# A layer's first norm: the token factor moved from the projections' input to their outputs, and its first loads reordered

### What is the reference?

```python
def rms_norm(x, g):
    xf = x.astype(jnp.float32)
    y = xf * lax.rsqrt(jnp.mean(xf * xf, axis=-1, keepdims=True) + EPS)
    return (y * g.astype(jnp.float32)).astype(x.dtype)
...
        h = rms_norm(x, norm_mix[i])                  # (1, 512, 1024)
        proj = (h @ w_in[i]).astype(f32)              # 1024 x 3840
        qa, ka, va, qb, fb, ib, gb, qc, kc, vc = jnp.split(proj, split_at, axis=-1)
        ya = dilated_attention(qa, ka, va, bias_a)    # softmax attention, 6 heads of 64
        yb = hgrn2(qb, fb, ib, gb, lb_all[i], ...)    # gated recurrence: silu(q), sigmoid(f), rms_norm(o) * silu(g)
        yc = moba_attention(qc, kc, vc, bias_c)       # block-sparse softmax attention, 6 heads of 64
        mix = jnp.concatenate([ya, yb, yc], axis=-1).astype(x.dtype)
        x = x + mix @ w_out[i]
        # then: x += GatedMLP(conv(up(rms_norm(x)))); x += sigmoid(rms_norm(x) @ w_pg) * (p @ w_pe); rms_norm(x)
```

### Which lines change?

- r no longer goes into `h`. ScalarE makes `h_hi` from the transposed `x` in PSUM times the gain, VectorE makes `h_lo` from the same bank. `h_full` and its scaling steps are gone.
- r is worked out while the first unit runs, and TensorE spreads it within that unit. It goes onto the outputs: VectorE multiplies the gates of the recurrence ("z", before the sigmoids) and the keys into SBUF tiles that ScalarE then reads; the values (four evictions instead of two), the queries and the rows of "bq" and "bg" get it as a scale of an eviction that was there.
- Unit 0 is loaded, rounded and split in two halves; the `w_lo` of the first half is VectorE's. Units 1 and 2 are queued right behind it, ahead of the small tables. The transposes of the small tables move from unit 0 to unit 2.

```diff
+        r_wide = values[:, 2:4, 2 * PAIR:3 * PAIR]
+        key_rows = (values[:, 0:2, 2 * PAIR:3 * PAIR], values[:, 0:4, FAR:FAR + P])
...
-            eng.wait_ge(whi_ready, u + 1)
+            eng.wait_ge(whi_ready, 1 if u == 0 and cols.start == 0 else u + 2)
...
+            for half, done in ((0, first_in), (1, raw_full[raw_slot(0)])):
+                ((matrix, _, _, c0, cols),) = UNITS[0][2]
+                k0, nk = half * KT // 2, KT // 2
+                sp.dma_start(raw_of(0).rearrange("p (k c) -> p k c", c=cols)[:, k0:k0 + nk, :],
+                             a[matrix][0][k0 * P:(k0 + nk) * P, c0:c0 + cols].rearrange("(k p) c -> p k c", p=P)).then_inc(done, 16)
+            load_unit(1)
+            load_unit(2)
...
-            load_unit(0)
...
-            load_unit(1)
-            load_unit(2)
...
-                    pe.wait_ge(lo_pool, 1)
+                    pe.wait_ge(lo_dve, 1)
...
-                    if u == 0 and b == 1 and k == 4:
+                    if u == 0 and b == 1 and k == 6:
+                        spread_r()
+                    if u == 2 and place == 0:
...
+            def spread_r():
+                pe.wait_ge(rows_rooted, 1)
+                for t in range(TT):
+                    pe.matmul(banks[7][:, t * P:(t + 1) * P], r_rows[:, t:t + 1].to_broadcast([P, P]), ident, start=True, stop=True)
+                pe.matmul(banks[5][0:TOK, 0:1], ident[:, OWN_AT:P], r_rows[:, TT - 1:TT], start=True, stop=True).then_inc(r_spread, 1)
...
-            pe.wait_ge(rows_rooted, 1)
-            for t in range(TT):
-                mm = pe.matmul(banks[1][:, t * P:(t + 1) * P], stat[:, 2, t:t + 1].to_broadcast([P, P]), ident, start=True, stop=True)
-            mm.then_inc(r_spread, 1)
...
+            def split_first(half):
+                act.wait_ge(*((first_in, 16) if half == 0 else (raw_full[raw_slot(0)], 16)))
+                cols = slice(half * UNIT // 2, (half + 1) * UNIT // 2)
+                act.activation(hi_of(0)[:, cols], raw_of(0)[:, cols], ACT.Copy).then_inc(whi_ready, 1)
+            def start_h(k):
+                act.wait_ge(x_turned, k + 1)
+                act.activation(h_hi[:, k, :, :], x_bank(k)[:, :].rearrange("p (t q) -> p t q", t=TT), ACT.Copy,
+                               scale=gain_cols[:, k:k + 1]).then_inc(h_hi_ready, 1)
...
-                        act.activation(forget[:, h, :], banks[first + b][:, :], ACT.Sigmoid)
-                        ins = act.activation(b_keys[:, h, :], banks[first + b][:, :], ACT.Sigmoid, scale=-1.0)
+                        act.wait_ge(z_scaled, h + 1)
+                        act.activation(b_keys[:, h, :], forget[:, h, :], ACT.Sigmoid, scale=-1.0)
+                        ins = act.activation(forget[:, h, :], forget[:, h, :], ACT.Sigmoid)
...
-                    act.activation(values[:, 0:2, i:i + PAIR], banks[first][:, :].rearrange("p (t c) -> p t c", t=2), ACT.Copy)
-                    act.activation(values[:, 2:4, i:i + PAIR], banks[first + 1][:, :].rearrange("p (t c) -> p t c", t=2), ACT.Copy)\
-                       .then_inc(taken_act, 1)
+                    if i == 2 * PAIR:
+                        wait_taken(act, FRONT - 4)
+                    for t in range(TT):
+                        ins = act.activation(values[:, t, i:i + PAIR], banks[first + t // 2][:, t % 2 * PAIR:(t % 2 + 1) * PAIR], ACT.Copy,
+                                             scale=r_rows[:, t:t + 1])
+                    ins.then_inc(taken_act, 1)
...
+                        act.wait_ge(k_scaled, pair + 1)
+                        key = key_rows[pair % 2]
                         for head in range(2):
                             rows = half_of(head)
-                            ins = act.activation(keys[rows, pair % (PAIRS // 2), head, :], bank[rows, :], ACT.Copy)
+                            ins = act.activation(as_blocks(keys[rows, pair % (PAIRS // 2), head, :], key), key[rows, :, :], ACT.Copy)
...
-            split_hi(0)
-            for k in range(KT):
-                act.wait_ge(h_scaled, k + 1)
-                act.activation(h_hi[:, k, :, :], h_full[:, k % 3, :].rearrange("p (t q) -> p t q", t=TT), ACT.Copy).then_inc(h_hi_ready, 1)
-                if k == 2:
-                    split_hi(1)
-            act.wait_ge(small_turned, 2)
-            act.activation(conv_cols[:, :, :], small[:, 0:8 * FT].rearrange("p (c b) -> p c b", c=4), ACT.Copy).then_inc(small_kept, 1)
-            for c in range(PLE // P):
-                ins = act.activation(p_x[:, c, 0:OWN], small[:, 256 + c * OWN:256 + (c + 1) * OWN], ACT.Copy)
-            ins.then_inc(p_hi_kept, 1)
+                if t == 0:
+                    act.wait_ge(small_turned, 1)
+                    act.activation(gain_cols[:, :], banks[0][:, 0:3 * KT], ACT.Copy).then_inc(small_kept, 1)
+                    act.wait_ge(small_kept, 1)
+            start_h(0)
+            split_first(0)
+            start_h(1)
+            start_h(2)
+            split_first(1)
+            for k in range(3, X_BANKS):
+                start_h(k)
+            split_hi(1)
+            for k in range(X_BANKS, KT):
...
+                    dve.wait_ge(unit_done, u + 1)
+                    dve.wait_ge(taken_dve, taken_count(u) - 1)
+                    for pair, bank in key_pairs(u):
+                        key = key_rows[pair % 2]
+                        dve.tensor_tensor(key, as_blocks(bank[:, :], key), r_across(key), ALU.mult).then_inc(k_scaled, 1)
                     for pair, bank in key_pairs(u):
                         dve.wait_ge(keys_hi_kept, pair + 1)
+                        key = key_rows[pair % 2]
                         for head in range(2):
                             rows, k = half_of(head), keys[:, pair % (PAIRS // 2), head, :]
-                            ins = dve.tensor_tensor(k[half_of(1 - head), :], bank[rows, :], k[rows, :].bitcast(F32), ALU.subtract)
+                            ins = dve.tensor_tensor(as_blocks(k[half_of(1 - head), :], key), key[rows, :, :],
+                                                    as_blocks(k[rows, :], key).bitcast(F32), ALU.subtract)
...
+            def rest_of_h(k):
+                dve.wait_ge(h_hi_ready, k + 1)
+                dve.scalar_tensor_tensor(out=h_lo[:, k, :, :], in0=x_bank(k)[:, :].rearrange("p (t q) -> p t q", t=TT),
+                                         scalar=gain_cols[:, k:k + 1], in1=h_hi[:, k, :, :].bitcast(F32),
+                                         op0=ALU.mult, op1=ALU.subtract).then_inc(h_lo_ready, 1)
+            rest_of_h(0)
+            split_lo(dve, 0, slice(0, UNIT // 2), lo_dve)
+            for k in range(1, X_BANKS):
+                rest_of_h(k)
             dve.wait_ge(rows_squared, TT)
...
-            root(stat[:, 2, :], stat[:, 1, :], stat[:, 3, :], stat_bits[:, :], rows_rooted)
+            root(r_rows[:, :], stat[:, 1, :], stat[:, 3, :], stat_bits[:, :], rows_rooted)
+            for k in range(X_BANKS, KT):
+                rest_of_h(k)
             dve.wait_ge(r_spread, 1)
-            dve.tensor_copy(r_wide[:, :], banks[1][:, :]).then_inc(r_kept, 1)
-            dve.wait_ge(r_kept, 1)
-            dve.wait_ge(small_kept, 1)
-            def scale_h(k):
-                dve.wait_ge(x_turned, k + 1)
-                if k >= 3:
-                    dve.wait_ge(h_lo_ready, k - 2)
-                dve.scalar_tensor_tensor(out=h_full[:, k % 3, :], in0=x_bank(k)[:, :], scalar=gain_cols[:, k:k + 1], in1=r_wide[:, :],
-                                         op0=ALU.mult, op1=ALU.mult).then_inc(h_scaled, 1)
-            scale_h(0)
-            for k in range(KT):
-                if k + 1 < KT:
-                    scale_h(k + 1)
-                dve.wait_ge(h_hi_ready, k + 1)
-                dve.tensor_tensor(h_lo[:, k, :, :], h_full[:, k % 3, :].rearrange("p (t q) -> p t q", t=TT), h_hi[:, k, :, :].bitcast(F32),
-                                  ALU.subtract).then_inc(h_lo_ready, 1)
-            dve.wait_ge(p_hi_kept, 1)
-            dve.tensor_tensor(p_x[:, :, OWN:2 * OWN], small[:, 256:256 + PLE // P * OWN].rearrange("p (c q) -> p c q", q=OWN),
-                              p_x[:, :, 0:OWN].bitcast(F32), ALU.subtract).then_inc(p_kept, 1)
+            dve.tensor_copy(r_wide, banks[7][:, :].rearrange("p (b c) -> p b c", b=2)).then_inc(r_kept, 1)
+            dve.tensor_copy(r_own[:, 0:1], banks[5][0:TOK, 0:1]).then_inc(r_kept, 1)
+            dve.tensor_scalar(r_own[:, 1:2], banks[5][0:TOK, 0:1], -SCALE, None, ALU.mult).then_inc(r_kept, 1)
...
+                if u and kind_of(u - 1) == "z":
+                    i, first = UNITS[u - 1][1], banks_of(u - 1)
+                    dve.wait_ge(unit_done, u)
+                    if i == 0:
+                        dve.wait_ge(r_kept, 3)
+                    for b in range(2):
+                        dve.tensor_tensor(as_blocks(forget[:, 2 * i + b, :], r_wide), as_blocks(banks[first + b][:, :], r_wide), r_wide,
```

(108 more changed lines are left out.)

### What does the profiler show before the change?

One profiled execution on the slowest core, in us unless ns is written; L12 is line 12 of the kernel. 1 busy time (PEld: TensorE's weight loads), 2 busy tenths in 40 slices (PEclk: granted clock), 3 DMA queues, 4 the chain that ended last, 5 costly groups with the idle time before them and its releaser, 6 DMA issues.

```text
span 347.4 us, 5221 instructions; the slowest of 8 cores (342.6 to 347.4 us)
## 1 busy us (share of the span) xinstructions
PE 290.1 (84%) x2001; PEld 250.3 (72%) x2001; DVE 229.6 (66%) x363; ACT 188.0 (54%) x276; POOL 180.5 (52%) x112
## 2 busy tenths in 40 slices
PE   1649999999999966998999987889998998776870
PEld 1536888988899933688789986878888896544650
DVE  0299454663851322348312369999999999999995
ACT  2462716144810403647360487778887888874622
POOL 0065001999930008007703284578868877999821
PEclk9858999999999995799999999899999999999986
DMA  6995363826300178846206989699999999992001
GB/s 189 273 273 179 114 212 103 244 54 190 120 3 2 27 179 257 261 84 183 69 2 192 322 256 322 206 286 294 279 288 287 369 349 302 332 324 106 2 0 30
DMA packets 57389, 65.72 MB, mean 189 GB/s; under 512 B 2041, under 2 KB 47489, under 8 KB 57365
## 3 DMA queue, kind: packets, MB, share of 16 engines
q1 hardware_dynamic: 57149, 65.28, 62.7%
q10 hardware_dynamic: 216, 0.11, 0.1%
HBM read 65.09 MB, written 0.29 MB: 188 GB/s over the span
## 4 chain that ended last, share of the span: by engine, by line
DVE 40%; PE 39%; DMA 8%; ACT 5%; issue 5%; SPq 1%; POOL 0%; DVEq 0%; ACTq 0%; POOLq 0%
PE bank L665 32%; DVE w_lo L447 15%; DVE w_lo_more L447 8%; DVE conv_y L1137 5%; DMA bias<-bias_table 4%; DMA raw_ring<-in_w_in 4%; DVE h_parts L1294 3%; ACT w_hi L881 3%; DVE up_rows L1180 3%; PE bank L561 2%; PE bank L619 1%; PE bank L601 1%; DVE act_x L1185 1%; PE bank L607 1%; PE bank L600 1%
## 5 line engine op out<-in xcount | busy, mean ns | idle before, releaser
L447 DVE TENSOR_TENSOR w_lo<-raw_ring,w_hi 128x2048 fp32r<-128x2048 f32 (+4 forms) x23 | 49.3, 2142 | 31.3 <-ACT w_hi L881 31.3
L665 PE MATMUL bank<-w_hi,h_parts 128*128 128x256 f32 (+2 forms) x368 | 67.1, 283 | 0.3 <-DVE keys L1122 0.2
L665 PE MATMUL bank<-h_parts,w_hi 128*128 128x512 f32 x160 | 55.4, 430 | 5.5 <-DVE h_parts L1294 5.5
L447 POOL TENSOR_TENSOR w_lo<-raw_ring,w_hi 128x1024 fp32r<-128x1024 f32 (+3 forms) x16 | 35.4, 2217 | 46.1 <-ACT w_hi L881 46.0
L665 PEld LDWEIGHTS bank<-w_hi,h_parts 128*128 128x128 f32 (+1 forms) x368 | 52.5, 174 | 2.7 <-issue 2.2
L665 PE MATMUL bank<-w_lo,h_parts 128*128 128x256 f32 (+2 forms) x184 | 50.4, 277 | 0.0
L881 ACT ACTIVATE w_hi<-raw_ring 128x2048 fp32r<-128x2048 f32 (+1 forms) x25 | 46.9, 1878 | 4.1 <-DMA raw_ring<-in_w_in 4.0
L1465 POOL TENSOR_TENSOR bias<-bias,b_keys 66x512 f32<-66x512 f32 x12 | 18.2, 1547 | 52.3 <-DMA bias<-bias_table 52.3
L665 PEld LDWEIGHTS bank<-h_parts,w_hi 128*128 128x128 f32 x160 | 30.9, 204 | 13.9 <-POOL w_lo L447 5.1
L665 PE MATMUL bank<-h_parts,w_lo 128*128 128x512 f32 x80 | 33.3, 416 | 0.0
L665 PEld LDWEIGHTS bank<-w_lo,h_parts 128*128 128x128 f32 (+1 forms) x184 | 32.0, 174 | 0.0
(11 more groups left out here) (207 smaller groups left out, 721.8 us busy)
## 6 DMA issues: line engine op xcount, KB each, us to landing
raw_ring<-in_w_in SPq DMA_DIRECT2D x11, 1024.0 KB, 6.6
raw_more<-in_w_up SPq DMA_DIRECT2D x9, 1024.0 KB, 7.2
raw_ring<-in_w_up SPq DMA_DIRECT2D x8, 1024.0 KB, 9.9
raw_late<-in_w_up SPq DMA_DIRECT2D x5, 1024.0 KB, 7.6
raw_late<-in_w_down SPq DMA_DIRECT2D x4, 1024.0 KB, 10.4
raw_more<-in_w_down SPq DMA_DIRECT2D x4, 1024.0 KB, 10.5
raw_ring<-in_w_out SPq DMA_DIRECT2D x3, 1024.0 KB, 13.4
raw_ring<-in_w_pg SPq DMA_DIRECT2D x3, 1024.0 KB, 9.3
```

What stands on the lines that cost most here:

```text
L447: eng.tensor_tensor(lo_of(u)[:, cols], raw_of(u)[:, cols], hi_of(u)[:, cols].bitcast(F32), ALU.subtract).then_inc(done, 1)
L665: mm = pe.matmul(dst, *((x, w) if weights_move else (w, x)), start=first and n == 0, stop=last and n == 2)
```

### How long did it take before?

| | before |
|---|---|
| time, median of 2 runs | 349.83 us (349.55 to 350.11) |
| the profiled execution: its time, and its span on the slowest core | 349.19 us, 347.4 us |
| spans of the eight cores | 342.6 to 347.4 us |
| TensorE (PE) busy | 290.1 us (84%) |
| VectorE (DVE) busy | 229.6 us (66%) |
| ScalarE (ACT) busy | 188.0 us (54%) |
| GpSimd (POOL) busy | 180.5 us (52%) |
| TensorE busy in 0 to 22.2 us, 22.2 to 36, 36 to 120 | 7.07 us, 13.09 us, 83.02 us of 84 |
| granted TensorE clock in 22.2 to 36 us, 36 to 120 | 0.79, 1.00 |

### What did the forecast say?

The prediction took loads and serial preparation of h to bound the start, then TensorE to 115 us. It summed -6.4 + 1 + 1.5 + 1 to about -3 us: likeliest 346.5 us, range 342.8 to 350.0.

### What happened to the run time?

Slower: a run takes 0.56% more time than it did.

The changed kernel takes 351.7 us (median of 22 runs), the kernel before 349.04 us (median of 21). Leaving out the slow runs (of the changed kernel the seven above 352.9 us, of the kernel before those of 362 us and more), the ratio is 1.0056 (95% interval 1.003 to 1.0083): slower by about 2 us, where the two medians differ by 2.7. The profiled execution took 349.91 us, with spans of 341.9 to 348.1 us on the eight cores.

What follows compares the result with a forecast made beforehand.

Steps and rivals of the forecast that it cites:

- the detour of gates and keys through VectorE: Output steps: VectorE multiplies z gates and keys before ScalarE reads them; give-backs of 1 us (gates), 1.5 and 1 us (keys).
- The start: Before the first products: they start near 16.3 us instead of 22.18; unit 0 is done near 32.5, 6.4 us won.
- That the win reaches the end if nothing gives it back: TensorE nearly always busy from first products to 115 us, so time won before them should reach the end.
- The gates: Before unit 2: unit 0's z is late because VectorE does r and a w_lo first; about 1 us given back.
- The keys: Key steps: rests read SBUF on both sides beside GpSimd; 1.5 us given back at the first keys, 1 at the last.
- The forecast's strongest rival: Key and gate steps and rests stretch beside GpSimd, six units each lose 1.5 us; 352.5 us, no separate chance given.
- That the late stages eat the gain: Rival theory from the experiments: win lost behind the projections, in stages VectorE and the clock rule; no chance given.

### Why the forecast of a small win was wrong

The forecast was 346.5 us, 3 us faster; measured was 0.56% slower, about 2 us. It priced the detour of gates and keys through VectorE at 3.5 us (1 and 2.5). The detour cost 7.2: with gates and keys taken straight from PSUM (r left out of them) the ratio to the kernel before falls from 1.0056 to 0.9849.

**The main cause** is that the keys go through VectorE before ScalarE can split them. With the keys alone taken straight from PSUM the changed kernel takes 0.9884 of the time before, where the change takes 1.0056: the difference is 1.72% of 349 us, 6.0 us, where the forecast had 2.5.

**The start: right in size.** The forecast said first products near 16.3 us instead of 22.18, unit 0 done near 32.5 instead of 38.9, 6.4 us won. In the medians of the eight cores the first product starts at 16.7 instead of 22.2 us, and unit 1 at 31.4 instead of 38.7, 7.3 us earlier. One step on the way came later than said: ScalarE was to be free for h at about 13.1 us, and on the slowest core its first step on h starts at 14.92.

**That the win reaches the end if nothing gives it back: right for most of it.** With gates and keys straight from PSUM the kernel takes 342.98 us against 348.61, and of 7.2 us won at unit 1 the medians show 5.3 at the end. The later stages alone do not take it.

**The gates: too small.** The forecast gave 1 us back for the late gates of unit 0. On all eight cores TensorE waits 1.7 to 1.8 us ahead of unit 2; on the slowest VectorE is in a `w_lo` until 34.2 us when the gates of unit 0 have been in PSUM since 32.7. With the gates alone straight from PSUM the ratio falls from 1.0056 to 0.9986, 2.4 us. This overlaps with the keys: both together are worth 7.2 us, not 8.4.

**The keys: the step that failed.** The forecast gave 2.5 us for them in all, 1.5 at the first keys and 1 at the last, because VectorE's rests would read SBUF on both sides while GpSimd is at work. It said that ScalarE would begin behind VectorE's multiplication, 0.7 us for each bank, but put no price on the order: VectorE is in other work when the bank is done, and three engines then follow one another. TensorE is done with the keys, VectorE first finishes a `w_lo` of 2.63 us, multiplies for 0.68, ScalarE splits for 1.27, VectorE takes the rests for 1.56, and only then are the banks free for the unit after next. From the end of unit 7 to that point the changed kernel takes 5.1 us (86.95 to 92.04). The kernel before took 2.8: unit 7 ended at 89.25 us by its chain, ScalarE split from 89.44, and the rests ended at 92.05:

```profile
89.44 1.19 ACT L917 ACTIVATE keys<-bank 64x512 fp32r<-64x512 f32 x2
```

```profile
86.84 2.74 DVE L447 TENSOR_TENSOR w_lo<-raw_ring,w_hi 128x2048 fp32r<-128x2048 f32 x1 [0.37 <-ACT w_hi L881]
90.66 1.39 DVE L1122 TENSOR_TENSOR keys<-bank,keys 64x512 fp32r<-64x512 f32 x2 [1.07 <-ACT keys L917]
```

The unit between them keeps TensorE busy for 2.9 us; 2.8 is hidden behind it, 5.1 is not, and TensorE stands idle for 2.1 to 2.4 us. With VectorE's multiplication kept as a useless one beside ScalarE's split, the kernel takes 0.9899 of the time before (0.9835 to 0.9962); 5.5 of the 6.0 us are back, so the multiplication as work is not the cost. The forecast priced work, where the chain through three engines had to be priced against the work that hides it.

The slower rests are there, but they are the smaller part. Four rests take 3.75 us at 82 us, against 2.79 at 142 us when GpSimd stands idle. By the timelines this holds VectorE's next `w_lo` back by about 0.6 us (its `w_hi` is ready at 85.33, it starts at 85.91), and the two rests of unit 7 take 1.56 us instead of 1.39: some 0.7 of the 2.4 us of idle TensorE on this core. At the second keys-and-queries unit, at 153 us, GpSimd stands idle and the rests take 1.39 us as before, and TensorE still waits 1.2 to 1.3 us on all cores.

Where the 6.0 us lie can be read from the medians of the eight cores, the change against the run with the keys straight from PSUM: 2.9 us at the recurrence's levels, 3.6 at the MLP's first rows, 4.8 at the end. So more than 1 us of it arises from the MLP on, where no keys are taken.

**Two terms were missing.** The small transposes that moved into unit 2: from its start to its end it takes 12.1 us instead of 11.2 on five cores, and 13.6 to 15.1 on the three where the clock fell behind the idle stretch ahead of it. And the clock. It fell in 80 to 100 us on six of eight cores (0.91, before 1.00), just behind the new idle stretch, and a second time in 200 to 240 us on six cores (0.91 instead of 0.96). From the first to the last rows of the MLP's first projection the cores took 73.7 to 76.1 us, 75.2 in the mean (before 73.7 on five cores and 76 on three, 74.6 in the mean); with the keys straight from PSUM 73.7 or 73.8 on all eight. The time is that of the slowest of eight cores, so a fall on some of them can count: over 16 runs of the change and 21 of the kernel before, the slowest core's span was 348.9 us in the mean against 346.9 before, the median core's 345.7 against 344.3.

**What stays open** is why the clock falls twice around the MLP's start in the change. The kernel before with only VectorE's detour added has the same idle stretch at the keys and still only one fall there (0.96 on all eight cores, 73.7 us), so the idle stretch alone does not bring the second; with the gates alone straight from PSUM four of eight cores fall twice. Nor does the count of falls settle a core's time: in the kernel before, three cores with one fall took 76 us.

**The forecast's strongest rival** had all six gate and key units hold TensorE up by 1.5 us each, by steps stretched beside GpSimd, and ended at 352.5 us. The measured 351.7 is near it by chance: three of the six units hold TensorE up, by 1.7 to 1.8, 2.1 to 2.4 and 1.2 to 1.3 us, and mainly by the order of the engines.

**That the late stages eat the gain** holds for a part only. With the keys put back, or with gates and keys, what was won in the front came out at the end (4.8 and 5.6 us in the medians, against the change). With the gates alone put back, 3.2 us won at the recurrence's levels shrank to 1.1 at the end, also in the medians. The detour alone, put into the kernel before, costs 1.4%, 4.9 us.

### What carries over to other kernels?

A factor that moves from an input to the outputs moves onto the paths that free the output buffers. Price that path from the producer's end to the buffer's release, engine after engine, with what each engine is doing when its turn comes, and hold it against the work of the unit in between: here 2.8 us behind a unit of 2.9 was free, and 5.1 left TensorE idle for 2.2. A factor put as a scale on an eviction that was there lengthened it by 0.1 us for the queries (0.28 to 0.36) and by 0.5 for the values (1.08 to 1.57, in four evictions instead of two), and set no new engine in front of it.

### What did the runs show of the hardware?

VectorE's shortest steps stretched to the length of GpSimd's. In the changed kernel's timeline r is worked out while GpSimd takes two halves of a `w_lo`, 4.76 us together:

```profile
22.04 0.16 DVE L1143 SCALAR_TENSOR_TENSOR r_rows<-stat,stat_bits 128x4 f32<-128x4 f32 x1
...
22.27 4.76 POOL L451 TENSOR_TENSOR w_lo<-raw_ring,w_hi 128x1024 fp32r<-128x1024 f32 x2 [1.15 <-ACT w_hi L909]
...
22.43 2.24 DVE L1142 SCALAR_TENSOR_TENSOR stat<-stat,r_rows 128x4 f32<-128x4 f32 x1
...
24.71 2.34 DVE L1143 SCALAR_TENSOR_TENSOR r_rows<-stat,r_rows 128x4 f32<-128x4 f32 x1
```

A step on 128x4 elements takes 0.16 us before GpSimd starts, then 2.24 and 2.34: the first ends at 24.67 us, where GpSimd's first half ends (22.27 + 2.38 = 24.65), the second at 27.05, where the other half ends (27.03). The Trainium skill, SBUF — State Buffer, section "SBUF: two separate sides", says that the SBUF port pair that these two engines share is an exclusive lock, held for a whole instruction, when VectorE's operation has two SBUF inputs and GpSimd's reads SBUF. The trace agrees, with these numbers. The first h steps, with one input in PSUM, took 0.72 us each (five in 3.61) beside GpSimd and were not held up. Here the 4.3 us lost on r cost little on this core, since TensorE asked for r only at 30 us. On three other cores TensorE waited 1.1 to 1.3 us at 25 to 28 us for the last two splits of h, which stand on VectorE behind these steps; they came to unit 1 as long after their first product as the others (14.4 to 14.7 us).

And idle stretches of 2.1 to 2.4 us at the keys were followed by a fall of the granted clock to 1.2 GHz on some cores and not on others: on six of eight in the change, on three of eight where only the detour was added to the kernel before (0.92, 0.91 and 0.86 in 80 to 100 us).
